# Stick-breaking attention in steps of one head pair by up to four key blocks, with row-half scores and column-half values

**Profiler page.** The page is one execution under the profiler, slowest core; times in us unless marked ns, Lnnn a source line. Parts: engine busy times, 40 slices in busy tenths (PEclk is TensorE's granted clock), DMA queues, the critical chain, the costliest instruction groups (busy, mean ns, idle before and its releaser), DMA issues. The chain is left out here.

```text
span 4033.6 us, 65844 instructions
## 1 busy us (share of the span) xinstructions
PE 3440.7 (85%) x23227; PEld 2453.1 (61%) x23228; DVE 1573.2 (39%) x2849; ACT 865.2 (21%) x1750; POOL 816.3 (20%) x761
## 2 busy tenths in 40 slices
PE   5699999899688888768888998999199999899970
PEld 1245454587477777668888987455066666566640
DVE  0131313030456656568888888222311111011126
ACT  0111111111111111134454554222011111111111
POOL 0000000000243333235444544000300000000014
PEclk8799999999699999879999999999599999999985
DMA  7411111111132222200000002233367667956348
GB/s 276 165 41 64 41 58 42 47 39 46 29 100 93 76 101 85 84 20 16 10 10 10 5 5 93 97 109 114 142 230 293 237 229 262 397 214 226 112 152 298
DMA packets 226873, 470.94 MB, mean 117 GB/s; under 512 B 20940, under 2 KB 63588, under 8 KB 225780
## 3 DMA queue, kind: packets, MB, share of 16 engines
q1 hardware_dynamic: 169720, 331.01, 23.1%
q10 hardware_dynamic: 44704, 100.48, 6.9%
q0 software_dynamic: 12384, 38.59, 2.9%
HBM read 354.81 MB, written 115.21 MB: 117 GB/s over the span
## 5 line engine op out<-in xcount | busy, mean ns | idle before, releaser
L592 PE MATMUL p_pm<-hT,w_in 128*128 128x512 f32 (+1 forms) x1600 | 563.5, 515 | 9.7 <-issue 8.1
L592 PEld LDWEIGHTS p_pm<-hT,w_in 128*128 128x128 f32 x1600 | 305.2, 191 | 268.0 <-issue 241.0
L1677 DVE TENSOR_TENSOR_SCAN a_prod<-a_keep,a_carry 128x516 f32<-128x516 f32 (+1 forms) x276 | 422.9, 1532 | 35.7 <-issue 28.5
L1765 POOL TENSOR_TENSOR a_A<-a_prod,a_beta 128x512 f32<-128x512 f32 (+1 forms) x276 | 343.2, 1247 | 421.7 <-DVE a_prod L1677 269.1
L2409 DVE TENSOR_TENSOR e_h_<-e_sg,e_pu 128x128 f32<-128x128 f32 x162 | 46.5, 287 | 829.7 <-PE e_pu L2299 829.7
L1533 PE MATMUL a_z<-keysT,a_QZ 128*128 (+2 forms) x2208 | 330.8, 297 | 40.3 <-DVE a_QZ L1724 39.5
L1533 PEld LDWEIGHTS a_z<-keysT,a_QZ 128*128 128x128 f32 (+1 forms) x2208 | 290.1, 204 | 45.2 <-issue 27.4
L2299 PE MATMUL e_pg<-e_wg,e_xT 128*64 128x256 f32 x2592 | 302.4, 387 | 16.2 <-DMA e_wu<-in_w_up 13.8
L2311 PE MATMUL e_py<-e_wd,e_hT 128*64 128x512 f32 x1296 | 313.9, 603 | 0.0
L2299 PE MATMUL e_pu<-e_wu,e_xT 128*64 128x128 f32 x5184 | 296.8, 273 | 0.0
L2299 PEld LDWEIGHTS e_pu<-e_wu,e_xT 128*64 128x64 f32 x5184 | 288.7, 137 | 11.6
(11 more groups left out here) (320 smaller groups left out, 4212.1 us busy)
## 6 DMA issues: line engine op xcount, KB each, us to landing
e_wg<-in_w_gate SPq DMA_DIRECT2D x32, 2048.0 KB, 9.3
e_wu<-in_w_up SPq DMA_DIRECT2D x32, 2048.0 KB, 15.1
e_wd<-in_w_down SPq DMA_DIRECT2D x32, 2048.0 KB, 16.9
w_ada<-in_w_ada SPq DMA_DIRECT2D x12, 2048.0 KB, 15.3
y_d<-d_zero SPq DMA_DIRECT2D x16, 1536.0 KB
y_d<-e_y_ ACTq DMA_DIRECT2D x162, 128.0 KB, 4.1
w_in<-in_w_in ACTq DMA_DIRECT2D x8, 1796.0 KB, 9.0
conv_d<-conv_out ACTq DMA_DIRECT2D x48, 256.0 KB, 2.0
```

The source lines that it names most:

```text
L592: mm = nc.tensor.matmul(out[:, 0:n], w[:, k, col:col + P], hT[:, k, a:a + n], start=(k == 0), stop=(k == KT - 1))
L1677: nc.vector.tensor_tensor_scan(flat(prod[a], n), flat(keep[a], n), flat(carry[a], n), 0.0, ALU.mult, ALU.add).then_inc(s_scan[a], 1)
L1765: G_.tensor_tensor(A[a][0:n], prod[a][0:n, :, 1:P + 1], beta[a][0:n], ALU.mult).then_inc(s_a[a], 1)
```

**Starting point.**

| what | value |
|---|---|
| median of 3 runs (lowest to highest) | 4029.9 us (4029.37 to 4030.79) |
| span of the profiled execution | 4033.6 us |
| attention scores, first and last start | 1706.4 us, 2503.4 us |
| busy in the whole span: PE, DVE, ACT, POOL | 3440.7, 1573.2, 865.2, 816.3 us |
| scores (L1533 PE), 2208 instructions | 330.8 us busy |
| values (L1565 PE), 2208 instructions, 64 columns each | 293.6 us busy |
| output projection (L1878 PE), 544 instructions, 512 columns | 243.9 us busy |

**Computes.**

```python
def sb_block(q, k, v, q_pos, k_pos):
    z = jnp.einsum('bqhd,bkhd->bhqk', q, k) * (SB_HEAD_DIM ** -0.5)
    earlier = k_pos[None, :] < q_pos[:, None]
    log_keep = jnp.where(earlier, jax.nn.log_sigmoid(-z), 0.0)
    log_w = jax.nn.log_sigmoid(z) + lax.cumsum(log_keep, axis=3, reverse=True) - log_keep
    a = jnp.where(earlier, jnp.exp(log_w), 0.0)
    return jnp.einsum('bhqk,bkhd->bqhd', a, v)
...
    ob = rms_norm(ob, p['onorm_b'])
```

**Change tried.** The function `sticks` is rewritten, with the same result. A step is now one pair of heads and up to four key blocks, cut as evenly as four allows, so that a turn of t blocks has 4 x ceil(t / 4) steps, 164 in all, and each step handles its two heads e = 0, 1 one after the other. A score product takes the 64 rows of its head alone (rows 0 to 63 or 64 to 127) and up to 512 key columns. The diagonal mask is added by a product with the identity in PSUM. A value product is turned round: values are stationary, 64 columns wide, the turned weights move, and the two heads of the pair write the two column halves of one accumulator, which is copied out and transposed back at the end of a turn. The scan starts from the earlier product's last column in place of a carry tile. Scores have two PSUM buffers a head, `keep` 2, `prod` 5, `beta` 3, and the weights are written over `beta`. ScalarE copies five of six turned tiles and VectorE the sixth. Every loop is unrolled. Of the lines taken away, which are in the listing above, the diff below shows none.

```diff
 def sticks(nc, g):
...
     s_out = g.sem("a_out")
+    def walk_of(turn):
+        if turn == 0:
+            return [[(PAST_BLOCK, P), (NEW_BLOCK, NEW)]]
+        left, out = turn, []
+        for k in range(-(-turn // PER), 0, -1):
+            size = -(-left // k)
+            out.append([(b, P) for b in range(left - size, left)])
+            left -= size
+        return out
+    tiles, first_of, last_of = [], {}, {}
+    for turn in range(g.T17):
+        first_of[turn] = len(tiles)
+        for s, blocks in enumerate(walk_of(turn)):
+            for c in range(PAIRS):
+                tiles.append((turn, s, c, blocks))
+        last_of[turn] = len(tiles) - 1
+    COUNT = len(tiles)
+    KEEPS, PRODS, BETAS = 2, 5, 3
...
+    def by_vector(p, e):
+        return e == 1 and p % 3 == 0
+    BACK = 4
+    ends_at = {last_of[t]: t for t in range(g.T17)}
     with ExitStack() as life:
...
+        zero = g.sb("a_zero", [P, 1], at=life)
+        q_in = [g.sb(f"a_qin{b}", [P, PAIRS, P], at=life) for b in range(2)]
+        keep = [[g.sb(f"a_keep{e}{b}", [P, WIDE + 1], at=life) for b in range(KEEPS)] for e in range(2)]
+        prod = [[g.sb(f"a_prod{e}{b}", [P, WIDE + 1], at=life) for b in range(PRODS)] for e in range(2)]
+        beta = [[g.sb(f"a_beta{e}{b}", [P, WIDE], at=life) for b in range(BETAS)] for e in range(2)]
+        AT = [[g.sb(f"a_AT{e}{b}", [P, PER, P], at=life) for b in range(2)] for e in range(2)]
+        oT = g.sb("a_oT", [P, PAIRS, P], at=life)
+        osq = past[:].rearrange("p (h d) -> p h d", h=H)
...
             @block.tensor
...
+                def score(p):
+                    turn, s, c, blocks = tiles[p]
+                    n, size, b = rows_of(turn), keys_of(p), p % 2
+                    if p == first_of[turn]:
+                        pe.wait_ge(s_q[turn % 2], 16 * (turn // 2 + 1))
+                        if turn == 1:
                             pe.wait_ge(s_kv, 32 * g.TILES)
+                    at = blocks[0][0] * P
+                    for e in range(2):
+                        rows = slice(e * DD, (e + 1) * DD)
+                        if p >= 2:
+                            pe.wait_ge(s_beta[e], p - 1)
+                        mm = nc.tensor.matmul(Z[e][b][0:n, 0:size], q_in[turn % 2][rows, c, 0:n], KT[rows, c, at:at + size],
                                               start=True, stop=True)
+                        if s:
+                            mm.then_inc(s_z[e], 1)
+                    if s == 0:
+                        for e in range(2):
+                            nc.tensor.matmul(Z[e][b][0:n, size - n:size], g.ident[0:n, 0:n], mask[0:n, 0:n],
+                                             start=False, stop=True, skip_group_check=True).then_inc(s_z[e], 1)
+                def turn_over(p, e):
+                    turn, s, c, blocks = tiles[p]
+                    n, first = rows_of(turn), WIDE - keys_of(p)
+                    pe.wait_ge(s_a[e], p + 1)
+                    if p:
+                        pe.wait_ge(s_ev[e], p)
+                    for j, (_, width) in enumerate(blocks):
+                        tr = nc.tensor.transpose(TR[e][0:width, j, 0:n], beta[e][p % BETAS][0:n, first + j * P:first + j * P + width],
+                                                 g.ident[0:n, 0:n])
+                    tr.then_inc(s_t[e], 1)
+                def weigh(p):
+                    turn, s, c, blocks = tiles[p]
+                    n = rows_of(turn)
+                    for e in range(2):
+                        pe.wait_ge(s_ev[e], p + 1)
+                    if p == first_of[turn] and turn >= 2:
+                        pe.wait_ge(end_dve.sem, end_dve(turn - 2, "o_n"))
+                        pe.wait_ge(end_act.sem, end_act(turn - 2, "o_sq"))
+                    for j, (block, width) in enumerate(blocks):
+                        for e in range(2):
+                            head = 2 * c + e
+                            mm = nc.tensor.matmul(acc[turn % 2][e * DD:(e + 1) * DD, c, 0:n], V[0:width, block, head * DD:(head + 1) * DD],
+                                                  AT[e][p % 2][0:width, j, 0:n], start=(p == first_of[turn] and j == 0),
+                                                  stop=True, skip_group_check=True)
+                    mm.then_inc(s_v, 1)
+                def back(turn):
+                    n = rows_of(turn)
+                    pe.wait_ge(s_wide, turn + 1)
+                    for c in range(PAIRS):
+                        tr = nc.tensor.transpose(acc[turn % 2][0:n, c, :], oT[:, c, 0:n], g.ident[:])
+                    tr.then_inc(s_back, 1)
+                score(0)
+                score(1)
+                for p in range(COUNT + BACK):
+                    if 2 <= p < COUNT + 2:
+                        weigh(p - 2)
+                    if p + 2 < COUNT:
+                        score(p + 2)
+                    if p < COUNT:
+                        turn_over(p, 0)
+                        turn_over(p, 1)
+                    if p - BACK in ends_at:
+                        back(ends_at[p - BACK])
             @block.scalar
...
+                def squash(p, e):
+                    turn = tiles[p][0]
+                    n, size = rows_of(turn), keys_of(p)
+                    to = slice(WIDE - size, WIDE)
+                    act.wait_ge(s_z[e], p + 1)
+                    if p >= KEEPS:
+                        act.wait_ge(s_scan[e], p - KEEPS + 1)
+                    else:
+                        act.wait_ge(s_mask, 2)
+                    nc.scalar.activation(keep[e][p % KEEPS][0:n, to], Z[e][p % 2][0:n, 0:size], ACT.Sigmoid, scale=-SCALE).then_inc(s_keep[e], 1)
+                    if p >= BETAS:
+                        act.wait_ge(s_t[e], p - BETAS + 1)
+                    nc.scalar.activation(beta[e][p % BETAS][0:n, to], Z[e][p % 2][0:n, 0:size], ACT.Sigmoid, scale=SCALE).then_inc(s_beta[e], 1)
+                def take(p, e):
+                    if by_vector(p, e):
+                        return
+                    turn, s, c, blocks = tiles[p]
+                    n = rows_of(turn)
+                    act.wait_ge(s_t[e], p + 1)
+                    if p >= 2:
+                        act.wait_ge(s_v, p - 1)
+                    if turn == 0:
+                        nc.scalar.copy(AT[e][p % 2][:, 0, 0:n], TR[e][:, 0, 0:n])
+                        nc.scalar.copy(AT[e][p % 2][0:NEW, 1, 0:n], TR[e][0:NEW, 1, 0:n]).then_inc(s_ev[e], 1)
+                    else:
+                        nc.scalar.copy(AT[e][p % 2][:, 0:len(blocks), :], TR[e][:, 0:len(blocks), :]).then_inc(s_ev[e], 1)
...
+                def widen(turn):
+                    n = rows_of(turn)
+                    act.wait_ge(s_v, last_of[turn] + 1)
+                    if turn:
+                        act.wait_ge(s_back, turn)
+                    nc.scalar.copy(oT[:, :, 0:n], acc[turn % 2][:, :, 0:n]).then_inc(s_wide, 1)
...
+                for p in range(COUNT + BACK + 2):
+                    for e in range(2):
+                        if p < COUNT:
+                            squash(p, e)
+                        if 2 <= p < COUNT + 2:
+                            take(p - 2, e)
+                    if p - BACK in ends_at:
+                        widen(ends_at[p - BACK])
+                    if p - BACK - 1 in ends_at:
+                        square(ends_at[p - BACK - 1])
             @block.vector
...
+                def walk(p, e):
+                    turn, s, c, blocks = tiles[p]
+                    n, first = rows_of(turn), WIDE - keys_of(p)
+                    dve.wait_ge(s_keep[e], p + 1)
+                    if p:
+                        dve.wait_ge(s_scan[e], p)
+                    if p >= PRODS:
+                        dve.wait_ge(s_a[e], p - PRODS + 1)
+                    before = p - PAIRS
+                    start = prod[e][before % PRODS][0:n, WIDE - keys_of(before):WIDE - keys_of(before) + 1] if s else 1.0
+                    V3.tensor_tensor_scan(prod[e][p % PRODS][0:n, first:][:, ::-1], keep[e][p % KEEPS][0:n, first:][:, ::-1],
+                                          zero[0:n, 0:1].to_broadcast([n, WIDE + 1 - first]), start, ALU.mult, ALU.add).then_inc(s_scan[e], 1)
+                def take(p):
+                    if not by_vector(p, 1):
+                        return
+                    turn, s, c, blocks = tiles[p]
+                    n = rows_of(turn)
+                    dve.wait_ge(s_t[1], p + 1)
+                    if p >= 2:
+                        dve.wait_ge(s_v, p - 1)
...
+                        V3.tensor_copy(AT[1][p % 2][:, 0:len(blocks), :], TR[1][:, 0:len(blocks), :]).then_inc(s_ev[1], 1)
...
+                def finish(turn):
+                    n = rows_of(turn)
                     dve.wait_ge(end_pool.sem, end_pool(turn, "o_r"))
+                    if turn:
+                        dve.wait_ge(s_out, turn * 16)
```

(223 more changed lines are left out.)

63 lines of the change are left out of this document (5 added, 58 removed).

**Forecast.** TensorE, VectorE and ScalarE near 3 us a step were to bound the attention; with waits 3.4 us for 164 steps, 558 us, the stage losing about 235 us, all on the path: 3795 us, between 3715 and 3895.

**After the run.** New time over old: 0.960, so faster.

The changed kernel takes 3871.7 us (median, 3866.1 to 3876.5) against 4030.4 us before: a ratio of 0.960, with a 95% interval of 0.9585 to 0.9613. The profiled execution spans 3869.6 us, 164.0 us less than before, and nearly all of it comes out of the attention: from its first to its last GpSimd product it took 1711.9 to 2507.1 us before and takes 1710.6 to 2342.7 us now, 163 us less.

A forecast was written before the change was run, and what follows sets the result against it.

The forecast's parts named there:

- TensorE set the pace before: Attention before the change, inside a turn: TensorE busy 19.76 of 20 us, 2.34 us a half-step, VectorE close behind.
- half-array products run side by side: TensorE score and value products: row halves do as well as column halves, score and value instructions 0.8 us each a step.
- the price of column halves: TensorE: two column-half products side by side go at 242 ns for 512 columns, 0.47 ns a column.
- the forecast's sum for TensorE: TensorE per step: scores 0.8, values 0.8, transposes 1.1, mask 0.25 us; about 3.0 us, 3.3 us with gaps.
- The slower case in the forecast: Neither kind of half side by side, plus 0.8 us of engine waits: 5.2 us a step, 4083 us in all; slower 0.04.
- VectorE needs 2.8 us a step and GpSimd 2.2 us: Attention step: two scans and a third of a copy, scaled to 430 columns, on VectorE; two 1258 ns products on GpSimd.
- in-order waits would bring three engines near 3 us to 3.4 us: Attention step: TensorE, VectorE and ScalarE stand near 3 us; in-order waits raise it to 3.4 us, 558 us for 164 steps.
- the turn changes would go: Attention between turns: scores no longer wait for a turn's end, so little is added beside the 558 us of steps.
- the 150 that the forecast read as lost between turns: Attention before the change: 276 half-steps give 646 us of about 800 us; changes of turn take the other 150 us.

**Why the prediction was right in direction and too high in its gain.**

**Main cause of the measured outcome.** The attention got cheaper on TensorE, which had set its pace, and stopped running dry between turns: from first to last product of weights it went from 795 to 632 us. But the new pace is set by VectorE's scan and GpSimd's product, which hold each other up: with nothing changed but the place of the scan's second input, zeros in PSUM in place of SBUF, the kernel took 3743.5 us, 128 us less, and TensorE was the limit again. So the change gained 159 us, and left another 128 us in this one collision.

**That TensorE set the pace before, and that half-array products run side by side: right.** The forecast took the price of column halves for row halves too. The measured score instruction of 512 columns cost 283 ns, more than the 242 ns assumed and far less than 448 ns on all rows; a value instruction of 128 columns 72 ns (156.9 us over 2176) against 60 ns. With the scan's zero in PSUM the 164 steps (one pair of heads by up to four key blocks) took 3.1 us each, from first to last product of weights 1708.6 to 2213.9 us, with TensorE the full engine; the forecast's sum for TensorE was 3.0 us, and 3.3 us with gaps. The slower case in the forecast, in which the halves take turns, did not arise.

**That VectorE needs 2.8 us a step and GpSimd 2.2 us: wrong, and this is the step that failed.** Both were scaled from mean durations in the kernel before, 1501 ns a scan and 1258 ns a product. Measured were 530.7 us of scans over 164 steps, 3.2 us a step for the scans alone in place of 2.5, and 557.0 us of products, 3.4 us a step in place of 2.2. The mean of 1501 ns was already a mixture: the scan took 1.22 us where GpSimd was idle and up to 2.26 us where it was not, and GpSimd was busy for only half of the stage (386 of the 820 us from 1700 to 2520 us). The forecast carried the mixture into a kernel that keeps both engines busy all the time, and treated the terms of two engines as independent, although they are done one after the other: a full step of two scans and two products recurred after 4.28 us. With the products moved to VectorE, so that nothing ran beside the scan, it took 1210 ns again and the kernel 3803.8 us.

The Trainium skill states the rule in "SBUF — State Buffer", section "SBUF: two separate sides": a VectorE operation with two SBUF inputs and a GpSimd operation that reads SBUF exclude each other on a shared pair of ports, and the one that starts second is blocked until the first is done. The trace agrees, in that the collision is there with the second input in SBUF and gone with it in PSUM, and in that one engine waits while the other works: in the kernel before, a scan that began with a product took 2.26 us in place of 1.22 us, and in the changed kernel scan and product end by turns, one about every 1.07 us. A pair is done every 2.15 us, some 0.35 us sooner than the two in a row without a collision (1.21 and 1.29 us). An estimate from the same runs says why: lone scans of 129 and 513 columns (425 and 1210 ns) leave about 0.16 us that does not grow with the columns, products of 128 and 512 columns (448 and 1287 ns) about 0.17 us, and these parts can fall into the other engine's time.

**That in-order waits would bring three engines near 3 us to 3.4 us: not needed.** With the scan's zero in PSUM the same pipeline kept TensorE busy for 414.0 of 420 us. The changed kernel's step took 3.85 us (632 us over 164), 0.45 us more than the 3.4 us of the forecast, and this is nearly all of the 77 us by which 3871.7 us missed 3795. That the time still fell into the range of 3715 to 3895 us is luck: the allowance for waits and the width of the range happened to cover a collision that the forecast did not know.

**That the turn changes would go: right in the main, and by estimate a larger part of the gain than the pace.** In the kernel before, a full step's work took 4.68 us inside a turn, and 4.28 us in the changed one; over the 136 full steps that the work comes to, this is about 55 us of the 159. The rest, about 100 us of the 150 that the forecast read as lost between turns, is by this arithmetic the turn changes'. Some 50 us stay with them (632 us less 136 times 4.28), where the forecast had little; VectorE's own four instructions at a turn's end come to 45.5 us, which would account for most of it. A wait put back at the start of each turn, for the scans of the turn before, cost 40.5 us. How the remaining part divides between the mask addition, the spreading of queries and the loops that were unrolled was not tried.

**What to carry to other kernels.**

When a change makes two engines busy at once that used to alternate, price each by its duration beside the other, not by its mean: a wide spread between the shortest and the longest instruction of one form is the sign to look for, and the timeline shows who was running. Where they exclude each other, as scan and product did here, their times add up as if they were one engine's. Before VectorE and GpSimd are given work side by side on SBUF, see whether one of two inputs of the VectorE operation can lie in PSUM, or whether VectorE does both sooner alone; here the first gave 128 us and the second 68 us. An engine freed of its work pays only up to the next engine's price.

**What was not expected of the hardware.**

A scan of 513 columns with both inputs in SBUF, one of them a broadcast zero, takes 1210 ns with GpSimd idle, and 1.9 to 2.05 us on the mean with GpSimd products beside it nearly all the time. The two take turns, and a pair is done every 2.15 us. The product of 512 columns, 1.18 us at its usual in the kernel before, takes 2.05 us then. With the zero in PSUM the scan takes 1219 ns and the product 1287 ns, although both run side by side. VectorE's own product of 512 columns takes 672 ns, so that VectorE alone (1.88 us) is quicker than the pair. Products on the two row halves of TensorE run side by side: 283 ns for 512 columns, against 448 ns on all rows.
